# The opening of an eight-core hybrid encoder kernel rewoven: where the first two x tiles land, how the first row norms are summed, and which engine does the last convolution tap

## The edit

The first tile gets a place of its own (x_first), so that tile 1 is loaded into xin in the prologue, behind four weight blocks and without waiting for tile 0. The constants and the first weight block are loaded ahead of where they were; the gates' weights come padded from the host. The squares of tile 0 are taken by ScalarE from x_first and summed over features on TensorE, in four column groups of 32 and then over the groups. Weighting of tile 0 and the low part of tile 1 are VectorE's. For the prefix tiles the last tap moves from ScalarE to VectorE, so that all four are there. The gates of tiles 0 and 1 are computed at other points, those of tile 1 in another PSUM bank, and slot 0 has an order of its own. Parts of the diff that only pass the new names on are left out.

```diff
@@ -139,7 +139,13 @@
             muls.append(("own_keep", (i,), {"q": "own_taps", "z": "own_gated"}.get(own_item(i)[0])))
 
     def kv(i):
-        add("kv_split", i)
+        add("kv_high", i)
+        add("kv_low", i)
+        if i + STAGES < KC:
+            add("kv_load", i + STAGES)
+
+    def kv_low(i):
+        add("kv_low", i)
         if i + STAGES < KC:
...
@@ -156,37 +162,62 @@
         late_muls()
         add("ba_project", m)
 
-    add("x_load", 0)
     add("setup")
-    add("kv_load", 0)
-    add("xt_load", 0)
-    for i in range(1, STAGES):
-        add("kv_load", i)
     for part in range(X_PARTS):
-        weigh(0, part)
-        split(0, part)
+        add("x_load", 0, part)
         if part == 1:
+            add("kv_load", 0)
+    add("kv_load", 1)
+    add("gates_load")
+    add("kv_load", 2)
+    add("kv_load", 3)
+    add("x_load", 1, 0)
+    for pair in range(2):
+        parts = (2 * pair, 2 * pair + 1)
+        for part in parts:
+            add("x_squares", part)
+        for part in parts:
+            weigh(0, part)
+        for part in parts:
+            split(0, part)
+        if pair == 0:
             kv(0)
-    add("x_sums", 0)
-    kv(1)
+    add("setup_masks")
+    kv_block(0, macro_blocks()[0], 0)
+    add("square_sums")
+    add("kv_high", 1)
+    add("square_parts")
+    kv_low(1)
+    kv_block(0, macro_blocks()[0], 1)
+    add("square_fold")
+    add("kv_high", 2)
+    add("x_scale", 0)
+    kv_low(2)
+    add("kv_high", 3)
     for i, b in enumerate(macro_blocks()):
-        for half in range(2):
-            kv_block(0, b, half)
-        if i + 2 < KC:
-            kv(i + 2)
         if i == 0:
-            scale(0)
-            add("x_load", 1)
-            add("xt_load", 1)
+            continue
+        kv_block(0, b, 0)
+        if i + 3 < KC:
+            add("kv_high", i + 3)
         if i == 2:
             add("gates", 0)
         if i == 3:
-            for part in range(X_PARTS):
-                weigh(1, part)
-                split(1, part)
-        if i == 4:
             add("sums", 0)
+        kv_block(0, b, 1)
+        if i + 2 < KC:
+            kv_low(i + 2)
+        if i == 1:
+            late_muls()
+            add("ba_project", 0)
+            add("xt_load", 1)
+        if i == 3:
             add("negated", 0)
+            add("scratch_zero")
+        if 2 <= i < 6:
+            weigh(1, i - 2)
+            split(1, i - 2)
+        if i == 6:
             add("x_sums", 1)
...
@@ -332,12 +363,47 @@
             if before >= 0:
                 add(name, before, *args)
 
+        if s == 0:
+            scale(1)
+            add("x_load", prepared, 0)
+            add("xt_load", prepared)
+            add("decays", 0)
+            late_taps()
+            add("silu", 0)
+            f(2)
+            add("turn_keys", 0)
+            held_taps()
+            add("keys_keys", 0)
+            add("gates", 1)
+            late_taps()
+            f()
+            add("products", 0)
+            add("sums", 1)
+            f()
+            add("diagonals", 0)
+            add("inverse_start", 0)
+            add("negated", 1)
+            subs += substitution(0)
+            for part in range(X_PARTS):
+                weigh(prepared, part)
+                split_part()
+                f()
+            sub(15)
+            add("keys_decayed", 0)
+            f()
+            add("inverse_out", 0)
+            add("turn_values", 0)
+            f()
+            add("x_sums", prepared)
+            f(100)
+            continue
+
         if s < OWN_U:
             scale(nxt)
         else:
             late_muls()
         if prepared is not None:
-            add("x_load", prepared)
+            add("x_load", prepared, 0)
             add("xt_load", prepared)
         add("decays", u)
...
@@ -603,6 +670,9 @@
         mt_own = x_at(at_x[3], (E8, P))
         g_upto_s = x_at(sample_at[1] + 4 * H_B * ST, (2, H_B, ST), F32R)
         sb("x_place", [P, 6 * KC * OW])
+
+        def raw_x(m):
+            return x_first if m == 0 else xin
 
         def per_chunk(x, n):
...
+
+        def tiny_of(u):
+
+            bank = db[0] if u == 1 else gb[1]
+            return bank[:, 0:PAIR * 2 * H_B], bank[:, 64:64 + 3 * E8]
 
...
@@ -817,31 +892,33 @@
         def _(sp):
             def setup():
                 sp.dma_start(cols[:], d["cols"]).then_inc(s["consts_loaded"], 16)
-                sp.wait_ge(s["ba_w_zeroed"], 1)
-                sp.dma_start(ba_w[:, :, 0:2 * H_B], d["w_ba"].rearrange("p (k i) -> p k i", k=KC))\
-                  .then_inc(s["ba_loaded"], 16)
-
-            def x_load(m):
+
+            def gates_load():
+                sp.dma_start(ba_w[:].rearrange("p k i -> p (k i)"), d["w_ba"]).then_inc(s["ba_loaded"], 16)
+
+            def x_load(m, part):
                 if m == 3:
 
                     for to, what in ((ws_t, "ws_t"), (bs, "bs"), (conv_halo, "conv_halo"), (state_s, "state")):
                         sp.dma_start(to[:].rearrange("p a b -> p (a b)"), d[what]).then_inc(s["state_loaded"], 16)
-                if m > 0:
+                if m == 1:
+                    sp.wait_ge(s["sq_ready"], 1)
+                elif m > 1:
                     sp.wait_ge(s["x_lo_ready"], X_PARTS * m)
                     sp.wait_ge(s["item_done"], number["ba_project", (m - 1,)] + 1)
                 if m == 0:
                     n = KC // X_PARTS * NW
-                    for part in range(X_PARTS):
-                        own = slice(part * n, (part + 1) * n)
-                        sp.dma_start(xin[:, own], d["x_prefix"][0][:, own]).then_inc(first_loaded[part], 16)
+                    own = slice(part * n, (part + 1) * n)
+                    sp.dma_start(x_first[:, own], d["x_prefix"][0][:, own]).then_inc(first_loaded[part], 16)
                 elif m == OWN_U:
                     sp.dma_start(xin[:, 0:KC * OW], d["x_own"]).then_inc(s["x_loaded"], 16)
                 else:
                     sp.dma_start(xin[:, 0:KC * NW], d["x_prefix"][m]).then_inc(s["x_loaded"], 16)
 
             def xt_load(m):
-                past(sp, s["sq_ready"], sums_of(m))
-                sp.dma_start(x_tok.rearrange("p a d -> p (a d)"), d["x_tokens"][m]).then_inc(s["xt_loaded"], 16)
+                if m > 1:
+                    sp.wait_ge(s["sq_ready"], sums_of(m))
+                sp.dma_start(x_tok.rearrange("p a d -> p (a d)"), d["x_tokens"][m - 1]).then_inc(s["xt_loaded"], 16)
                 if m == OWN_U:
                     sp.dma_start(x_tok_s, d["x_sample"]).then_inc(s["xt_loaded"], 16)
...
@@ -978,7 +1057,7 @@
                 pool.engine_nop().then_inc(s["masks_ready"], 1)
 
             def x_split(m, part):
-                if m == 0:
+                if m <= 1:
...
@@ -1085,23 +1165,30 @@
                 act_.wait_ge(s["consts_loaded"], 16)
                 act_.activation(neg_a[:], cols[:, COL_ALOG:COL_ALOG + H_B], ACT.Exp).then_inc(s["neg_a_exp"], 1)
 
+            def x_squares(part):
+
+                n = KC // X_PARTS * NW
+                own = slice(part * n, (part + 1) * n)
+                act_.wait_ge(first_loaded[part], 16)
+                act_.activation(first_squares[:, own], x_first[:, own], ACT.Square).then_inc(s["sq_ready"], 1)
+
             def x_weigh(m, part):
                 if m == 0:
-                    if part == 0:
-                        gate_weights()
-                    act_.wait_ge(first_loaded[part], 16)
-                elif part == 0:
+                    return
+                if part == 0:
                     act_.wait_ge(s["x_loaded"], 16 * (m + 1))
                 x = per_chunk(xin, width_of(m))
                 for k in range(KC)[part_of(part)]:
                     last = act_.activation(x[:, k], x[:, k], ACT.Copy, scale=cols[:, COL_N1 + k:COL_N1 + k + 1])
                 last.then_inc(s["x_weighted"], 1)
 
+            def square_parts():
+                act_.wait_ge(s["parts_pe"], 1)
+                act_.activation(square_sum[:, 0:NW], hb[0][:, 0:NW], ACT.Copy).then_inc(s["r_halo"], 1)
+
             def x_sums(m):
-                act_.wait_ge(s["xt_loaded"], 16 * (m + 1) + (16 if m == OWN_U else 0))
+                act_.wait_ge(s["xt_loaded"], 16 * m + (16 if m == OWN_U else 0))
                 n = PAIR + (1 if m == OWN_U else 0)
-                if m == 0:
-                    act_.wait_ge(s["masks_ready"], 1)
                 for i in range(PAIR):
                     act_.activation(x_tok[:, i], x_tok[:, i], ACT.Square, accum_out=sum_tok[:, i:i + 1])\
...
+                act_.wait_ge(s["ln_x"], m)
                 act_.activation(r_tok[:, 0:n], r_tok[:, 0:n], ACT.Exp, scale=-0.5).then_inc(s["rstd_ready"], 1)
 
             def x_scale(m):
 
                 act_.wait_ge(s["rows_pe"], m + 1)
-                if m > 0:
-                    act_.wait_ge(s["pr_free"], number["project", (m - 1, blocks[-1])] + 1)
-                    act_.wait_ge(s["r_ready"], m)
```

(120 more changed lines are left out.)

25 lines of the change are left out of this document (11 added, 14 removed).

## What the kernel has to compute

```python
h = rms_norm(x, norm1)
p = h @ w_in                 # columns u_A, v_A, q, k, v_B, z, beta, a
qkv_c = silu(causal_conv(qkv, buf, conv_w))      # depthwise, four taps
k = l2norm(k)
beta = sigmoid(b_raw)
g = -exp(a_log) * softplus(a_raw + dt_bias)
# gated delta rule, in chunks of 64 tokens, solved with a triangular inverse;
# then the gated norms, the output projection, and a SwiGLU FFN
```

## The kernel as it stood

| what | before |
|---|---|
| median of 3 runs | 752.14 us |
| the profiled execution | 753.03 us |
| its span on the slowest core (core 6) | 751.3 us |
| spans of the 8 cores | 733.9 to 751.3 us |
| TensorE, weight load, VectorE, ScalarE, GpSimd busy | 90%, 87%, 62%, 55%, 30% |
| granted TensorE clock, cores 6 and 7; the other six | 0.930, 0.934; 0.963 to 0.975 |
| load of x tile 1 issued; landed (chain of waits) | 23.89 us; 34.23 us |
| first weight block issued by; first projection matmul | 9.52 us; 14.93 us |

### Profiler output for the unedited kernel

One profiled execution on the slowest core, in us unless ns is written; L12 is line 12 of the kernel. 1 busy time (PEld: TensorE's weight loads), 2 busy tenths in 40 slices (PEclk: granted clock), 3 DMA queues, 4 the chain that ended last, 5 costly groups with the idle time before them and its releaser, 6 DMA issues.

```text
span 751.3 us, 16919 instructions; the slowest of 8 cores (733.9 to 751.3 us)
## 1 busy us (share of the span) xinstructions
PE 679.6 (90%) x6712; PEld 649.9 (87%) x6712; DVE 467.9 (62%) x980; ACT 416.0 (55%) x950; POOL 227.1 (30%) x413
## 2 busy tenths in 40 slices
PE   2858889999999999999979978997999999999995
PEld 2858879989899898898979878877999999999995
DVE  3773657647568476685776738368966666665441
ACT  5659584574664937656367473355554444436441
POOL 3042614425236252360554764134500000000000
PEclk9989888878888999999999999899999999999998
DMA  8703150120400304001033332016545555555531
GB/s 206 254 2 113 15 165 12 44 82 12 125 13 12 115 13 132 13 13 58 11 96 93 89 97 85 31 29 176 195 154 184 174 182 172 174 178 195 187 116 59
DMA packets 56519, 76.53 MB, mean 102 GB/s; under 512 B 39256, under 2 KB 41304, under 8 KB 54520
## 3 DMA queue, kind: packets, MB, share of 16 engines
q1 hardware_dynamic: 56440, 75.45, 32.8%
HBM read 72.02 MB, written 3.42 MB: 100 GB/s over the span
## 4 chain that ended last, share of the span: by engine, by line
PE 41%; DVE 25%; ACT 14%; issue 10%; DMA 4%; POOL 3%; SPq 1%; DVEq 0%; ACTq 0%; POOLq 0%
PE bank L1871 9%; PE bank L1872 8%; PE bank L1873 8%; DVE kv L1805 5%; DVE work L1517 4%; ACT kv L1382 4%; PE bank L1990 2%; PE bank L1977 2%; PE bank L2109 2%; DMA work<-w_kv 1%; ACT m_sb L1261 1%; DMA x<-x_prefix 1%; PE bank L2067 1%; DVE work L1584 1%; DVE work L1671 1%
## 5 line engine op out<-in xcount | busy, mean ns | idle before, releaser
L1871 PE MATMUL bank<-x,kv 128*128 128x260 f32 (+3 forms) x1048 | 321.6, 307 | 31.4 <-DVE kv L1506 14.9
L1872 PE MATMUL bank<-x,kv 128*128 128x260 f32 (+3 forms) x1048 | 309.6, 295 | 0.0
L1873 PE MATMUL bank<-x,kv 128*128 128x260 f32 (+3 forms) x1048 | 309.6, 295 | 0.0
L1871 PEld LDWEIGHTS bank<-x,kv 128*128 128x128 f32 x1048 | 209.1, 200 | 36.9 <-DVE kv L1506 14.9
L1872 PEld LDWEIGHTS bank<-x,kv 128*128 128x128 f32 x1048 | 209.6, 200 | 0.5 <-issue 0.2
L1873 PEld LDWEIGHTS bank<-x,kv 128*128 128x128 f32 x1048 | 209.0, 199 | 0.0
L1517 DVE SCALAR_TENSOR_TENSOR work<-cin_sb,cols_sb,work 128x256 f32<-128x256 f32 (+1 forms) x204 | 128.0, 627 | 38.4 <-ACT work L1151 27.0
L1805 DVE TENSOR_TENSOR kv<-kv 128x1024 fp32r<-128x1024 f32 (+1 forms) x68 | 88.9, 1325 | 60.6 <-ACT kv L1382 60.5
L1382 ACT ACTIVATE kv<-kv 128x1024 fp32r<-128x1024 f32 (+1 forms) x80 | 88.5, 1116 | 15.6 <-PE bank L1873 11.9
L1151 ACT ACTIVATE work<-cin_sb,cols_sb 128x256 f32<-128x256 f32 (+1 forms) x68 | 34.7, 510 | 106.0 <-DVE cin_sb L1477 105.8
L985 POOL TENSOR_TENSOR x<-x 128x520 fp32r<-128x520 f32 (+1 forms) x28 | 36.7, 1311 | 143.4 <-ACT x L1138 143.2
(11 more groups left out here) (253 smaller groups left out, 1067.8 us busy)
## 6 DMA issues: line engine op xcount, KB each, us to landing
kv<-w_items SPq DMA_DIRECT2D x66, 512.0 KB, 3.8
kv<-w_down SPq DMA_DIRECT2D x16, 704.0 KB, 4.7
x<-x_tokens SPq DMA_DIRECT2D x8, 1024.0 KB, 9.9
x<-x_prefix SPq DMA_DIRECT2D x6, 1040.0 KB, 7.2
work<-w_kv SPq DMA_DIRECT2D x8, 512.0 KB, 8.8
x<-x_own SPq DMA_DIRECT2D x1, 1120.0 KB, 6.6
out_y<-x SPq DMA_DIRECT2D x4, 272.0 KB, 2.2
x<-x_prefix SPq DMA_DIRECT2D x4, 260.0 KB, 5.9
```

The costliest lines, as they stand in the source:

```text
L1871: pe.matmul(out, w_h, x_h, start=start, stop=False)
L1872: pe.matmul(out, w_h, x_l, start=False, stop=False)
L1873: return pe.matmul(out, w_l, x_h, start=False, stop=stop)
```

## Measured

The kernel now needs 1.5% less time.

The changed kernel takes 740.01 us (median of 4 runs, 739.63 to 745.05) against 752.37 us before (median of 4, 751.51 to 755.67): ratio 0.9849, 95% interval 0.981 to 0.9888. The kernel before, run 33 more times for the experiments, had a median of 751.53 us.

What follows compares the result with a forecast made beforehand. TensorE, 90% busy, was taken to bound the kernel. Gains of 3 + 5 + 1 + 2.5 + 1 = 12.5 us, against charges of 2 us for VectorE and 0.5 us for clock, gave 742 us, range 736.5 to 748.5.

Steps and rivals of the forecast that it cites:

- the opening and slot 0: Prologue and first slot: gains of 3 (first start), 5 (early load), 1 (clock), 2.5 (gates) and 1 us (looser slot), 12.5 us.
- the tap and the clock: Later slots: 2 us charged over six slots for VectorE's added taps, 0.5 us for the granted clock of 0.81 there.
- the added taps: Later slots: eight fourth taps add some 2.5 us a slot to VectorE, busy 16.80 of 20 us; 2 us charged.
- the vanished handoffs: Later slots: handoffs to ScalarE and back vanish, set against the added taps; no separate size given.
- The early load of tile 1: Prologue: tile 1, loaded at once and split during the prologue, takes 5 us off TensorE's 8.0 us wait.
- The first start: First projection matmul, after a 14.9 us wait: earlier constants and weight block, weighting on VectorE; 3 us off.
- VectorE would pace the prologue: Prologue: VectorE needs some 3.5 us a block against TensorE's 2.9 us, giving back about 3 of 8 us.
- The 1 us for the clock: Around the 8.0 us wait TensorE's mean clock fell to 0.70; filling the gap returns 1 us.
- The gates' chain: TensorE's 3.5 us wait on the gates: moving their chain early saves 2.5 us of it.
- a looser slot 0: Slot 0: a looser slot gives about 1 us more, beside the gates' 2.5 us.

Runs made afterwards that it cites:

- run 33: Not a label but a count: the kernel before, unchanged, was run 33 more times for the experiments; median 751.53 us.

## Afterwards

### Why the prediction was right in its time and wrong in its reasons

The forecast was 742 us, 736.5 to 748.5, and the measured time is 740.01 us. The sum came out near by luck, because two errors of about the same size cancelled: the opening and slot 0 were to give 12.5 us, and all of the change without the tap gave nothing (mean span of all cores 742.6 against 741.9 us before); the tap and the clock were to cost 2.5 us, and the tap gave 9.1 us on top of the rest (742.6 to 733.5 us). In the old order the tap alone gave 5.9 us, so the parts do not simply add up.

The main cause of the gain is the last convolution tap, moved from ScalarE to VectorE. With it put back alone the kernel took 748.97 us, a ratio of 1.0002 to the kernel before; moved alone in the kernel before, it gave 745.67 us, a ratio of 0.9932. The forecast had it as a cost: VectorE was already busy 16.80 of 20 us in the later slots, and 2 us were charged for the added taps, with the vanished handoffs as a mere relief. That step failed. VectorE did get fuller (from 17.41 to 18.68 of 20 us on one and the same core), but TensorE did not idle more there (16.6 before, 16.7 us with the change, in slots 1 to 5), and these slots took 236.0 and 234.8 us. What the tap cost was less its time than the place where ScalarE stood: each tap made ScalarE wait until VectorE had scaled the block (before, 32 waits between 100 and 336 us), with the work of the triangular solve and of the next tile behind it in its queue. A kernel in which VectorE does the tap and ScalarE only waits at the old place lost 6.4 us of the 9.1 us; one in which ScalarE only does a copy of nearly that size, without the wait, lost 1.3 us, which is not clear of noise. The Trainium skill, "Trainium Architecture — The Big Picture", section "Inside one NeuronCore", says that each engine has its own instruction stream and that they meet only through semaphores. The trace agrees: in a wait of 5.53 us at one tap nothing ran that stood behind it in ScalarE's stream. What such a wait costs is another matter: the work behind that one could have begun only 0.8 us sooner, as it needed something of VectorE too. So the waits of ScalarE cannot be added up to a price, and how the 6.4 us spread over the single taps stays open.

Part of it was paid in TensorE's clock. With the tap back on ScalarE all eight cores spent 10.2 us of slot 0 at half speed (1.2 GHz), with the change 0 to 6.8 us; TensorE's longest wait there was 4.5 and 3.0 us. Over the whole kernel the mean clock was 0.963 with the tap back and 0.968 with the change, which on a span of some 740 us is up to about 4 of the 9.1 us (an estimate, span times one less clock: 27.8 against 23.4 us; where TensorE idles at half speed nothing is lost). The wait does its harm without that too: among cores with the same 6.8 us at half speed, slot 0 took 44.7 to 44.8 us where ScalarE only waits, against 40.4 to 41.6 us with the change.

The early load of tile 1 was forecast to take 5 us from the wait of 8.0 us at the end of the prologue. It gave nothing. Loaded late in the changed kernel, the mean of the cores was 733.8 against 733.5 us; loaded early in the kernel before, it was 741.4 against 741.9 us, and the wait was still 7.7 us. The step that failed was to take the request at 23.89 us for the cause, because the chain of waits runs through that transfer. The forecast also had the wait on the first block after the prologue; it stands before the seventh of the eight blocks of tile 0, which needs nothing of tile 1. The transfer ended at about the time at which ScalarE came to that tile in its queue anyway. What ended last was ScalarE's queue, with four parts of tile 1 weighed and split in one piece ahead of a tap for which VectorE stood 4.3 us. With only the tap moved to VectorE the longest wait there fell from 7.8 to 4.7 us on the same core.

The first start was forecast 3 us sooner and came 2.3 us sooner (12.61 against 14.93 us); this mechanism was right as far as the timeline shows it; no run isolated it. That VectorE would pace the prologue was right as well: it was busy 9.57 of 10 us from 40 to 50 us. But it cost more than the 3 us put down for it: TensorE's waits for VectorE's scaled blocks up to 110 us fell from 10.0 to 8.7 us only, where 5 us were forecast. Start, load and clock together were put at 9 us, and the start of slot 0 moved by 5.1 us, from 54.6 to 49.5 us. Of that, the tap accounts for 1.7 us (with it put back slot 0 began at 51.2 us). The 1 us for the clock was not measured by itself; the time at half speed ahead of slot 0 fell from 6.8 to 13.7 us a core to 0 to 6.8 us.

The gates' chain and a looser slot 0 were forecast at 3.5 us. The wait itself fell as forecast, from 3.5 to 0.4 us, but slot 0 grew from 37.7 to 39.5 us. With slot 0 in the order of the other slots it took 38.0 us, with a wait for the gates of 3.9 us, and the mean of the cores was 729.9 us instead of 733.5. The step took a removed wait for removed time, while others (2.8 and 3.0 us) took its place.

What stays open: the slowest core gained 12.4 us and the mean of the cores 8.4 us. The pair has four executions each. In 26 more executions of the kernel before no core was under a clock of 0.94, and their median was 750.6 us; against that the gain is 10.6 us, so up to 2 us of the 12.4 may be scatter. Which part of the change makes up the difference between the tap alone (736.0 us) and the full change (733.5 us) was not isolated, beyond the early load, which is not it.

### What to carry to other kernels

Before giving an engine a small operation in a chain of another one, look at what stands behind it in its queue: the wait can hold up all of that, and the operation's own time may be the small part. Price it by a run that keeps the wait and drops the work, and one the other way round; the idle time shown at the wait is not its price. Here 0.35 us more on the busier VectorE beat 0.51 us on the idler ScalarE. When a wait is put down to a transfer by the chain of waits, ask when the engine that takes the data would have come to it; one run with the transfer moved alone answers that. And a removed wait counts only when the marks of its stage move: date the stages, and compare those.

### What the runs showed of the hardware

TensorE's granted clock falls to exactly half for stretches of 3.4 to 10.2 us, seven to fourteen times per core in each profile, and in slot 0 of these kernels after or inside waits; the mean clock of 0.968 of the changed kernel stands for a loss of up to 23.4 us (span times one less clock). A wait of 3 us can thus be worth more than its length, but need not be: after the same two waits of 2.8 and 3.0 us core 1 of the changed kernel stayed at 1.00 and core 3 had 6.8 us at half speed, and slot 0 took 38.8 and 41.6 us. The Trainium skill, "TensorE: Matmul & The Clock Gate", section "What's actually happening", gives half clock as the state of an idle array; the trace agrees for the kernel with the last tap put back on ScalarE, with 0.50 from 81.3 us on, inside a wait of 4.5 us.

Cores 6 and 7 of the profile before ran at 0.81 from 86 to 248 us, but for a few us, while the other cores of their die were at 1.00 outside their half-speed stretches, and all cores had 1.00 from 600 to 700 us, where TensorE is busy throughout. So dense work on all cores alone does not bring this level on; what does stays open.

VectorE slows down while GpSimd works on the same memory. In the changed kernel on core 0 GpSimd spreads the gates from 27.37 us on, for 5.55 us, and VectorE's three taps take 2.84 us there instead of 1.53 us, while the transfers are as busy in both places (DMA share 1.00 and 0.88). On core 1 the same three taps take 2.84 us under the same work of GpSimd from 61.60 us on, with a DMA share of 0.00:

```profile
20.27 1.53 DVE L1635 SCALAR_TENSOR_TENSOR work<-cin_sb,cols_sb,work 128x256 f32<-128x256 f32 x3
...
27.20 2.84 DVE L1635 SCALAR_TENSOR_TENSOR work<-cin_sb,cols_sb,work 128x256 f32<-128x256 f32 x3
29.97 2.06 DVE L1624 TENSOR_TENSOR kv<-work,kv 128x1024 fp32r<-128x1024 f32 x1
```

The low part of a weight block likewise took 2.06 us instead of 1.22. The Trainium skill, "GPSIMD Engine Reference", section "Specifications", says that the two engines share interfaces to SBUF, which VectorE's instructions with two SBUF inputs contend for; the trace agrees for these two kinds.
